# A merge of two branches: 18 in place of 12 of its 24 retention terms computed ahead of it

**Trace summary.** How to read it: one execution, slowest core, us unless ns; L and a number is a source line. 1 busy time by engine, 2 the same in 40 slices (tenths; PEclk the granted TensorE clock), 3 DMA queues, 4 the chain that set the end, 5 groups by cost and what they waited for, 6 DMA issues and landing times.

```text
span 1405.0 us, 21033 instructions; the slowest of 8 cores (1399.9 to 1405.0 us)
## 1 busy us (share of the span) xinstructions
PE 1218.7 (87%) x6889; PEld 622.8 (44%) x7009; DVE 585.3 (42%) x1297; ACT 521.6 (37%) x1045; POOL 94.6 (7%) x129
## 2 busy tenths in 40 slices
PE   1688999999998889884767777899989999999994
PEld 0233444444445555563534443344434444444442
DVE  2243112113255756663756575533672122111155
ACT  2453111111156666575555655421373111110022
POOL 1000000000000032122010000100000000000000
PEclk9999999999999999997977889999999999999997
DMA  9924995566246212430110101374130433122313
GB/s 172 199 73 71 165 158 80 83 98 109 39 97 182 53 36 49 83 61 20 35 38 10 38 24 28 61 202 95 31 61 1 81 70 60 22 42 43 61 53 127
DMA packets 20602, 105.63 MB, mean 75 GB/s; under 512 B 2066, under 2 KB 8466, under 8 KB 11922
## 3 DMA queue, kind: packets, MB, share of 16 engines
q0 software_dynamic: 11664, 77.63, 31.6%
q1 hardware_dynamic: 8834, 26.66, 5.5%
HBM read 161.98 MB, written 15.74 MB: 126 GB/s over the span
## 4 chain that ended last, share of the span: by engine, by line
PE 70%; DVE 11%; issue 7%; ACT 6%; DMA 4%; POOL 1%; DVEq 1%; ACTq 0%; another core or an unknown queue 0%; POOLq 0%
PE P L539 16%; PE P L545 15%; PE P L565 14%; PE P L995 7%; PE P L595 3%; DMA sb_adas<-w_ada 3%; PE P L582 2%; PE P L805 2%; PE P L1020 2%; PE P L833 1%; DVE sb_acc L1086 1%; ACT sb_xT L1865 1%; DMA sb_adal<-w_ada 1%; ACT sb_uT L1737 1%; PE P L823 1%
## 5 line engine op out<-in xcount | busy, mean ns | idle before, releaser
L539 PE MATMUL P<-sb_uT,sb_ring 128*128 128x512 bf16 x1028 | 251.1, 384 | 19.7 <-ACT sb_uT L1737 15.7
L545 PE MATMUL P<-sb_uT,sb_ring 128*128 128x512 bf16 x1037 | 249.3, 381 | 1.0
L1127 DVE TENSOR_TENSOR sb_hT<-sb_sa,P 128x512 bf16<-128x512 f32 x132 | 90.7, 687 | 363.2 <-PE P L545 338.4
L565 PE MATMUL P<-sb_hT,sb_ring 128*128 128x512 bf16 x1033 | 228.0, 379 | 1.2
L1765 ACT ACTIVATE sb_sa<-P 128x512 f32<-128x512 f32 x132 | 78.6, 596 | 337.1 <-PE P L539 337.0
L539 PEld LDWEIGHTS P<-sb_uT,sb_ring 128*128 128x128 bf16 x1056 | 103.2, 99 | 144.2 <-issue 25.6
L545 PEld LDWEIGHTS P<-sb_uT,sb_ring 128*128 128x128 bf16 x1056 | 104.0, 98 | 126.5 <-issue 3.5
L565 PEld LDWEIGHTS P<-sb_hT,sb_ring 128*128 128x128 bf16 x1056 | 103.0, 98 | 125.0 <-issue 2.3
L1719 ACT ACTIVATE sb_sq<-sb_xT 128x512 f32<-128x512 f32 x96 | 57.4, 623 | 167.7 <-DVE sb_xT L1134 72.2
L1134 DVE SCALAR_TENSOR_TENSOR sb_xT<-P,sb_modG,sb_xT 128x512 f32<-128x512 f32 x48 | 36.0, 751 | 138.7 <-PE P L565 138.7
L595 PE MATMUL P<-sb_ring,sb_uT 128*128 128x512 bf16 x362 | 88.7, 385 | 1.3 <-issue 0.2
(11 more groups left out here) (239 smaller groups left out, 1389.8 us busy)
## 6 DMA issues: line engine op xcount, KB each, us to landing
sb_ring<-w_ffn POOLq DMA_DIRECT2D x22, 1024.0 KB, 9.4
sb_adal<-w_ada POOLq DMA_DIRECT2D x14, 1024.0 KB, 13.6
sb_ring<-w_ffn POOLq DMA_DIRECT2D x16, 704.0 KB, 6.5
x_spill<-sb_xT SPq DMA_DIRECT2D x3, 2048.0 KB, 8.5
sb_xT<-x_spill SPq DMA_DIRECT2D x3, 2048.0 KB, 22.5
y<-sb_xT SPq DMA_DIRECT2D x6, 1024.0 KB, 3.9
sb_adas<-w_ada POOLq DMA_DIRECT2D x4, 1024.0 KB, 26.6
sb_xT<-x POOLq DMA_DIRECT2D x2, 2048.0 KB, 61.9
```

Source lines behind the costliest of these rows:

```text
L539: ins = e.matmul(out=P[pi][:], lhsT=v[:, kc, 0, q * 128:(q + 1) * 128], rhs=uT[:, kc, g_slice(g)], start=(kc == 0), stop=(kc == 7))
L545: ins = e.matmul(out=P[pi + 1][:], lhsT=v[:, kc, 1, q * 128:(q + 1) * 128], rhs=uT[:, kc, g_slice(g)], start=(kc == 0), stop=(kc == 7))
L565: ins = e.matmul(out=P[4 + k % 2][:], lhsT=v[:, f, :], rhs=hT[n][f][:, g_slice(g)], start=(f == 0), stop=(f == 21))
L1127: e.tensor_tensor(out=hT[n][2 * i + q][:, g_slice(g)], in0=sa[n][k % 2][:], in1=P[2 * (k % 2) + 1][:], op=ALU.mult).then_inc(*h_ready[n].a ...
```

**Timings so far.**

| what | value |
|---|---|
| time, median of 3 runs | 1403.4 us (1403.35 to 1404.75) |
| the profiled execution: time, span of its slowest core | 1406.49 us, 1405.0 us |
| spans of the 8 cores | 1399.9 to 1405.0 us |
| PE busy | 1218.7 us, 87% |
| DVE, ACT, POOL busy | 585.3, 521.6, 94.6 us (42%, 37%, 7%) |
| mean granted TensorE clock | 0.955 |
| chain of waits, by engine | PE 70%, DVE 11%, issue 7%, ACT 6%, DMA 4% |
| mLSTM heads and their rest | about 615 to 895 us of the span |
| merge | about 895 to 991 us |
| an early multiply on VectorE (L1621) | 12 times, 0.686 us (median) |

**Computes.**

```python
r = _head_norm(r_outs[0] + r_outs[1], p['ret_gn']) * jax.nn.silu(rg)        # retention, 4 heads
ret_branch = r.astype(dt) @ p['w_ret_up']                                   # 1024 -> 1024
hm = jax.nn.sigmoid(mo) * (m_outs[0] + m_outs[1])                           # mLSTM, 4 heads
m_branch = _head_norm(hm, p['m_gn']).astype(dt) @ p['w_m_up']               # 512 -> 1024
gates = jax.nn.sigmoid(bg).reshape(B, L, N_DIR, D_MODEL)                    # bg = u @ part of w_in, 1024 -> 2 x 1024
merged = gates[:, :, 0] * ret_branch + gates[:, :, 1] * m_branch
return merged.astype(dt) @ p['w_out']
```

**Modification.** The constant `EARLY` goes from 12 to 18. Heads 1, 2 and 3 of the mLSTM stage make one more early tile each: its gate behind the third projection, its term behind the fourth value projection. Behind the last head seven early tiles (11 to 17) stand in place of four, and the mLSTM gates of tiles 0 to 3 go behind them. The weights are cut anew (three slots each of `upA` and `upB`, two of `up`), the results of tiles 12 to 17 have buffers of their own, and the reload of the residual waits for the sum of tile 12 in place of 11. A tile has 28 matmuls in all; for tiles 12 to 17, 12 of them stay in the merge and 16 go ahead of it.

```diff
@@ -288,8 +288,8 @@
 
         FFN_FILLS = {n: [('w13', n, i) for i in range(11)] + [('w2', n, dc) for dc in range(8)] for n in (0, 2)}
         FILLS = (FFN_FILLS[0] + [(k, h) for h in H4 for k in ('rA', 'rB')]
-                 + [('mqv', 0), ('mqv', 1), ('upA', 0), ('mqv', 2), ('mqv', 3), ('upA', 1), ('upB', 0), ('upB', 1)]
-                 + [('up', dc) for dc in range(4, 8)]
+                 + [('mqv', 0), ('mqv', 1), ('upA', 0), ('mqv', 2), ('mqv', 3), ('upA', 1), ('upA', 2), ('upB', 0), ('upB', 1), ('upB', 2)]
+                 + [('up', dc) for dc in range(6, 8)]
                  + [('vo', i) for i in range(2)] + FFN_FILLS[2])
         FILL_NO = {k: i for i, k in enumerate(FILLS)}
         ring_full = [sig("ring_full%d" % s, FILLS[s::4], 16) for s in range(4)]
@@ -433,17 +433,20 @@
 
 
         DG = [(dc, g) for dc in range(8) for g in G3]
-        EARLY = 12
+        EARLY = 18
         early_ps = sig("early_ps", [(k, i) for k in range(EARLY) for i in 'gr'])
         early_g = sig("early_g", range(EARLY))
         early_r = sig("early_r", range(EARLY))
 
         PROJ = []
         for h in H4:
-            PROJ += [('x', h, 0, 0), ('vo', h, 0), ('x', h, 0, 1), ('vo', h, 1), ('x', h, 0, 2), ('vo', h, 2), ('x', h, 1, 0), ('vo', h, 3),
-                     ('x', h, 1, 1), ('x', h, 1, 2), ('x', h, 0, 3), ('vo', h, 4), ('g', 2 * h), ('x', h, 1, 3), ('vo', h, 5),
-                     ('r', 2 * h), ('g', 2 * h + 1), ('r', 2 * h + 1)]
-        PROJ += [(i, k) for k in range(8, EARLY) for i in 'gr'] + [('mg', k) for k in range(4)]
+            PROJ += [('x', h, 0, 0), ('vo', h, 0), ('x', h, 0, 1), ('vo', h, 1), ('x', h, 0, 2)]
+            PROJ += [('g', 3 * h - 1)] if h > 0 else []
+            PROJ += [('vo', h, 2), ('x', h, 1, 0), ('vo', h, 3)]
+            PROJ += [('r', 3 * h - 1)] if h > 0 else []
+            PROJ += [('x', h, 1, 1), ('x', h, 1, 2), ('x', h, 0, 3), ('vo', h, 4), ('g', 3 * h), ('x', h, 1, 3), ('vo', h, 5),
+                     ('r', 3 * h), ('g', 3 * h + 1), ('r', 3 * h + 1)]
+        PROJ += [(i, k) for k in range(11, EARLY) for i in 'gr'] + [('mg', k) for k in range(4)]
         PROJ_NO = {k: i for i, k in enumerate(PROJ)}
 
         def proj(*key):
@@ -462,8 +465,12 @@
 
         def early(k):
 
-            b = (16, 17, 18, 19, 20, 21, 22, 23, 15, 1, 2, 3)[k]
-            return xT[:, b // 8, b % 8, :]
+            if k < 13:
+                b = (16, 17, 18, 19, 20, 21, 22, 23, 15, 1, 2, 3, 4)[k]
+                return xT[:, b // 8, b % 8, :]
+
+            return (Wq[:, 0:4, :].rearrange("p a b -> p (a b)"), Wq[:, 4:8, :].rearrange("p a b -> p (a b)"), Mh[:].rearrange("p a b -> p (a b)"),
+                    consts[:, 384:896], consts[:, 896:1408])[k - 13]
 
         def gate_of(k, i):
 
@@ -926,10 +933,14 @@
                     pe_m_x(e, h, c, w)
                     pe_ret_rest(e, 3, at) if h == 0 else pe_m_rest(e, h - 1, at)
                     at += 1
+                    if h > 0 and (c, w) == (0, 2):
+                        pe_early_g(e, 3 * h - 1)
                     if 3 * c + w < 4:
                         pe_m_vo(e, h, 3 * c + w)
                         pe_ret_rest(e, 3, at) if h == 0 else pe_m_rest(e, h - 1, at)
                         at += 1
+                        if h > 0 and (c, w) == (1, 0):
+                            pe_early_r(e, 3 * h - 1)
             if h == 0:
                 for at in (11, 12, 13):
                     pe_ret_rest(e, 3, at)
@@ -938,7 +949,7 @@
             pe_m_x(e, h, 0, 3)
             pe_m_vo(e, h, 4)
             pe_m_t(e, h, 0)
-            pe_early_g(e, 2 * h)
+            pe_early_g(e, 3 * h)
             pe_m_sc(e, h, 0)
             pe_m_cl(e, h, 0)
             pe_m_x(e, h, 1, 3)
@@ -946,39 +957,45 @@
             pe_m_cl(e, h, 1)
             pe_m_vo(e, h, 5)
             pe_m_cl(e, h, 2)
-            pe_early_r(e, 2 * h)
-            pe_early_g(e, 2 * h + 1)
+            pe_early_r(e, 3 * h)
+            pe_early_g(e, 3 * h + 1)
             if h > 0:
                 pe_m_hm(e, h - 1, 0)
             pe_m_t(e, h, 1)
             pe_m_cl(e, h, 3)
-            pe_early_r(e, 2 * h + 1)
+            pe_early_r(e, 3 * h + 1)
             if h > 0:
                 pe_m_hm(e, h - 1, 1)
 
         def pe_m_c(e):
-            pe_early_g(e, 8)
+            pe_early_g(e, 11)
             pe_m_rest(e, 3, 0)
-            pe_early_r(e, 8)
+            pe_early_r(e, 11)
             pe_m_rest(e, 3, 1)
-            pe_early_g(e, 9)
+            pe_early_g(e, 12)
             pe_m_rest(e, 3, 2)
-            pe_early_r(e, 9)
+            pe_early_r(e, 12)
             pe_m_rest(e, 3, 3)
-            pe_early_g(e, 10)
+            pe_early_g(e, 13)
             pe_m_rest(e, 3, 4)
-            pe_early_r(e, 10)
+            pe_early_r(e, 13)
             pe_m_rest(e, 3, 5)
-            pe_early_g(e, 11)
+            pe_early_g(e, 14)
             pe_m_rest(e, 3, 6)
-            pe_early_r(e, 11)
+            pe_early_r(e, 14)
+            pe_early_g(e, 15)
             pe_m_rest(e, 3, 7)
+            pe_early_r(e, 15)
+            pe_early_g(e, 16)
+            pe_m_rest(e, 3, 8)
+            pe_early_r(e, 16)
+            pe_early_g(e, 17)
+            pe_m_rest(e, 3, 9)
+            pe_early_r(e, 17)
             pe_merge_mm(e, 0, 'mg', pe_proj(e, 'mg', 0))
-            pe_m_rest(e, 3, 8)
             pe_merge_mm(e, 1, 'mg', pe_proj(e, 'mg', 1))
-            pe_m_rest(e, 3, 9)
+            pe_m_hm(e, 3, 0)
             pe_merge_mm(e, 2, 'mg', pe_proj(e, 'mg', 2))
-            pe_m_hm(e, 3, 0)
             pe_merge_mm(e, 3, 'mg', pe_proj(e, 'mg', 3))
             pe_m_hm(e, 3, 1)
 
@@ -1013,7 +1030,8 @@
                     if dc == 0:
                         e.wait_ge(*mg_ready.after((21 + g, 'sum')))
                         if g == 0:
-                            e.wait_ge(*sig_ready.after((22, 'mg')))
+
+                            e.wait_ge(*sig_ready.after((23 if MERGE_NO[(23, 'rg')] % 8 == 4 else 22, 'mg')))
                     if k >= 2:
                         e.wait_ge(*xo_ready.after(GD[k - 2]))
                     for kc in range(8):
@@ -1601,6 +1619,8 @@
                 dve_m_rest(e, h - 1, 6)
             else:
                 dve_ret_rest(e, 3, 6)
+            if h > 0:
+                dve_early(e, 3 * h - 1)
             dve_m_conv(e, h, 1, 1)
             if h > 0:
                 dve_m_rest(e, h - 1, 7)
@@ -1637,15 +1657,15 @@
             dve_m_wcol(e, h, 1)
             if h > 0:
                 dve_m_rest(e, h - 1, 9)
-            dve_early(e, 2 * h)
+            dve_early(e, 3 * h)
             dve_m_s(e, h, 3)
-            dve_early(e, 2 * h + 1)
+            dve_early(e, 3 * h + 1)
 
         def dve_m_c(e):
             for at in range(10):
                 dve_m_rest(e, 3, at)
-                if at in (1, 3, 5, 7):
-                    dve_early(e, 8 + at // 2)
+                if at in (1, 3, 5, 6, 7, 8, 9):
+                    dve_early(e, (1, 3, 5, 6, 7, 8, 9).index(at) + 11)
 
         def dve_merge(e):
             for k, (dc, g) in enumerate(DG):
@@ -2043,6 +2063,9 @@
             e.wait_ge(*rec_ready.after((h, j)))
             if h > 0 and j in (0, 4):
                 e.wait_ge(*m_norm.after((h - 1, 7 if j == 0 else 11)))
+            elif j == 0:
+                e.wait_ge(*osr_out[0].end())
+                e.wait_ge(*osr_out[1].end())
             for s, t in enumerate(PAIRS[j]):
                 ins = e.activation(out=hac[:, t, :], in_=nd[k % 2][:, s, 0:128], func=AF.Identity, scale=rec[k % 2][:, s, 0:1])
             ins.then_inc(*h1_ready.at((h, j)))
@@ -2191,19 +2216,17 @@
             act_m_rest(e, 2, 14)
             for at in range(15):
                 act_m_rest(e, 3, at)
-                if at in (0, 2, 4, 6):
-                    act_early(e, 8 + at // 2)
-                elif at in (8, 9):
-                    act_merge_gate(e, at - 8, 'mg')
-                elif at in (11, 13):
-                    act_merge_gate(e, 2 + (at - 11) // 2, 'mg')
+                if at in (0, 2, 4, 6, 7, 8, 9):
+                    act_early(e, (0, 2, 4, 6, 7, 8, 9).index(at) + 11)
+                if at in (10, 11, 13, 14):
+                    act_merge_gate(e, (10, 11, 13, 14).index(at), 'mg')
 
         def act_merge_gate(e, k, i):
             e.wait_ge(*mg_ps.after((k, i)))
             if k < 4:
                 e.wait_ge(*msilu_ready.end())
             else:
-                free = k - 4 if k < EARLY else {EARLY: EARLY - 3, EARLY + 1: EARLY - 1}.get(k, k - 2)
+                free = k - 4 if k < EARLY else max(k - 2, EARLY - 1)
                 e.wait_ge(*mg_ready.after((free, 'sum')))
             bank = proj('mg', k) if k < 4 else mg_bank(k, i)
             e.activation(out=gate_of(k, i)[:], in_=bank[:], func=AF.Tanh, scale=0.5).then_inc(*sig_ready.at((k, i)))
@@ -2357,14 +2380,15 @@
                 elif h == 1:
                     pool_fill(e, ('upA', 1), w_upA[1])
```

(29 more changed lines are left out.)

**Forecast.** TensorE was taken to bound the merge, but not the kernel before it. Merge -20.7, heads +5 and the rest behind the last head +7 sum to -8.7 us, so 1394.7 us, range 1388.0 to 1400.5 us.

**Effect.** Run time stayed within half a per cent, down by 0.35%.

| | before | after |
|---|---|---|
| time, median of 6 runs | 1403.69 us (1403.35 to 1404.75) | 1399.18 us (1396.18 to 1400.77) |
| ratio | | 0.9965, interval 0.9952 to 0.9977 |
| profiled execution: time, span | 1406.49, 1405.0 us | 1396.18, 1394.6 us |
| spans of the cores in it | 1399.9 to 1405.0 us | 1390.3 to 1394.6 us |

The kernel is 4.5 us faster. The profiled execution of before, at 1406.49 us, lies above all six timed ones, and that of after is the fastest of its own six, so the two spans differ by more (10.4 us) than the times do. From the page of after: span; busy time by engine; the chain of waits by engine.

The account below looks back on a forecast made before the run.

Parts of the forecast that it names:

- The merge loses 20.7 us: In the merge, bound by TensorE: six tiles of 3.45 us leave it and shorten it in full, 20.7 us.
- The heads cost 5 us: In the three heads: a new gate where PE is nearly full and a new term cost 1.7 us each head.
- That clock gain: In the third head, clock 0.82: filled gaps could keep the clock higher, worth a few microseconds more, the range's low end.
- The stretch behind the last head costs 7 us: Behind the last head: three more tiles, 10.4 us of work against 11.5 us free, not all hidden, cost 7 us.
- the last steps come 5 to 7 us later: Behind the last head: steps 8 and 9 come behind more groups, some 5 to 7 us later.
- the longest idle time, 4.95 us ahead of the transposes, only moves with step 9: Behind the last head: the 4.95 us idle before 888.50 moves with step 9 rather than being filled.
- The three banks as the way to slower: Heads and rest: PSUM banks tie early groups to VectorE's order, costing 15 + 10 us; 1408 us, chance 0.07 for slower.

**Why the prediction was right in direction and too high in size.**

**The cause.** The change gained 4.5 us (1403.7 to 1399.2 us, ratio 0.9965) because the merge, which is TensorE at full rate, lost 20.7 us, while what went ahead of it found too little free time. Of the six tiles moved, the three put into the mLSTM heads gave most of their 10.4 us: with these alone the kernel also measured 0.9965 of before, and the mean of its cores fell by 7.3 us. The three put behind the last head gave less than nothing: with these alone it measured 1.0017, since the stretch there grew from 39.1 to 52.3 us, 13.2 us for 10.4 us of matmuls.

The forecast was 8.7 us less, 1394.7 us, in a range of 1388.0 to 1400.5 us. The measured 1399.2 us lies in it near its upper end, and partly by luck: the stretch behind the last head cost 6.2 us more than forecast and the heads 3.1 us less; with the heads at their forecast cost the time would have left the range.

**The merge loses 20.7 us: right.** 96.5 us became 75.8 us, as six tiles at 3.45 us each say.

**The heads cost 5 us: too much, 1.9 us measured.** Heads 1 to 3 took 175.8 us before and 177.7 us after (178.5 in a second profiled execution, 179.4 with the heads' part alone). A gate in front of a nearly full stretch was thought to push all behind it; it pushed little. Two things in the trace go with that, and no run separates them: part of the work fell into a wait (TensorE's wait of 3.05 us for ScalarE in head 2 became 2.11 us on core 0), and the filled stretch was granted more clock. The two parts of head 2, core 0, before

```profile
739.80:771.10 31.30, 22.59 (x178) 15.57 (x176) 22.21 (x69) 16.68 (x46) 1.91 (x2) 0.82 0.04 10
771.10:798.50 27.40, 20.35 (x120) 11.37 (x121) 14.51 (x45) 17.24 (x40) 1.27 (x2) 0.83 0.02 6
```

and after (clock is the number behind POOL's):

```profile
734.40:765.80 31.40, 24.10 (x193) 16.51 (x191) 22.75 (x69) 17.26 (x47) 1.91 (x2) 0.95 0.04 10
765.80:795.10 29.30, 21.76 (x122) 12.22 (x122) 14.65 (x46) 17.32 (x40) 2.37 (x4) 0.77 0.36 68
```

The first part holds eight gate and eight term matmuls more in about the same 31.3 us, at a clock of 0.95 in place of 0.82. The second part, at 0.77 in place of 0.83, gave some of it back. That clock gain was named as a possibility only. And it was not had everywhere: on cores 2, 3 and 6 the first part of head 2 took 33.9 to 34.0 us at a clock of 0.88, where before it took 31.1 to 32.0 us on every core. The new term (L840) behind nearly the same wait, on core 0 and then on core 3:

```profile
755.17 0.22 PE L867 MATMUL P<-sb_m_wv,sb_m_kmtok 128*128 128x130 bf16 x1 [2.11 <-ACT sb_m_Cpb L2049]
755.29 1.89 PE L840 MATMUL P<-sb_rT,sb_ring 128*128 128x512 bf16 x8
```

```profile
752.68 0.22 PE L867 MATMUL P<-sb_m_wv,sb_m_kmtok 128*128 128x130 bf16 x1 [2.13 <-ACT sb_m_Cpb L2049]
752.81 3.22 PE L840 MATMUL P<-sb_rT,sb_ring 128*128 128x512 bf16 x8
```

**The stretch behind the last head costs 7 us: the step that failed, 13.2 us measured.** The last head's remaining work is cut into numbered steps between the early groups, and its norm, with the transposes of the norm's result, needs the last one, step 9. The prediction had two parts. The first, that the last steps come 5 to 7 us later: step 9 began 25.5 us into the stretch before (881.20) and 33.9 us after (887.72), so 8.4 us later. The second, that the longest idle time, 4.95 us ahead of the transposes, only moves with step 9, so nothing was put behind it: but from step 9 to the first transpose it was 7.3 us before and 12.0 us after. Step 9's first matmul before, in PE's timeline (after, it is at 887.72):

```profile
881.20 0.22 PE L860 MATMUL P<-sb_m_wv,sb_m_kmtok 128*128 128x130 bf16 x1
```

That second piece, 4.7 us, is a loop through three engines' orders. ScalarE's tanh of tile 16's gate (the first `sb_consts` row) and VectorE's multiply of tile 16 free two of the three banks. Both stood in their engine's program behind operations that need TensorE's step 9:

```profile
888.32 0.67 ACT L2059 ACTIVATE sb_m_nd<-P 128x260 f32<-128x260 f32 x2 [4.20 <-PE P L887]
889.56 0.69 ACT L2070 ACTIVATE sb_xT<-sb_m_nd,sb_m_rec 128x128 f32<-128x128 f32 x2 [0.57 <-DVE sb_m_rec L1521]
890.16 0.57 ACT L2187 ACTIVATE sb_consts<-P 128x512 f32<-128x512 f32 x1
```

```profile
893.67 0.49 DVE L1536 BATCH_NORM_STATS2 sb_m_bn<-sb_xT 128x6 f32<-128x128 f32 x2
894.26 0.25 DVE L1542 BATCH_NORM_AGGREGATE sb_m_mv<-sb_m_bn 128x2 f32<-128x6 f32 x2
894.46 0.69 DVE L1641 SCALAR_TENSOR_TENSOR sb_consts<-sb_consts,P 128x512 f32<-128x512 f32 x1
```

TensorE's last early term wants the bank that the tanh reads: it waited 2.54 us, started at 890.88 and then ran mostly at half clock, 3.39 us for 8 matmuls in place of 1.89. TensorE's first mLSTM gate wants the bank that the multiply reads, and starts at 895.40, 0.9 us after the multiply does. TensorE's program has two such gates before the transposes. And ScalarE, between its norms, has the tanh of the first:

```profile
891.70 1.64 ACT L2077 ACTIVATE sb_m_hbf<-sb_xT,sb_m_nm,sb_m_rs 128x128 bf16<-128x128 f32 x4
897.44 0.60 ACT L2232 ACTIVATE sb_ycv<-P 128x512 f32<-128x512 f32 x1 [4.11 <-PE P L1012]
897.94 1.64 ACT L2077 ACTIVATE sb_m_hbf<-sb_xT,sb_m_nm,sb_m_rs 128x128 bf16<-128x128 f32 x4
```

It sat idle for 4.11 us until that gate had ended, with four of the eight norms that the first transposes need behind it in its queue. TensorE's own order alone would have put the transposes behind the second gate, only some 0.7 us earlier than they came (they waited 0.70 us). The Trainium skill, in PSUM — Partial Sum Buffer, section Engine vs sequencer instructions, says that the queues of ScalarE and VectorE are strictly first in, first out; the trace agrees, by these 4.11 us. With the tanh and the multiplies of tiles 16 and 17 placed ahead of the head's last steps, step 9 came as late as with the change (34.0 us into the stretch), but the first transpose 7.2 us behind it and not 12.0: the 4.95 us of idle time were then filled but for 1.37 us. The stretch fell to 47.7 us and the kernel to 1393.8 us (0.9929 of before). So it is shown that the order of these four operations made the second piece; which of them is enough is not, since they were moved together.

The first piece, 8.4 us, stays with either order. 5.2 us of it are plain matmuls, for 13 groups of 8 stand ahead of step 9 in place of 10. The waits there of over a microsecond sum to 7.5 us (2.10, 2.38, 1.69 and 1.28) in place of 4.7 us (2.31 and 2.37), 2.8 us more. That the three banks make these waits is read from the trace only: each ends with the tanh or the multiply that reads the bank. No run with a fourth bank was made.

**The three banks as the way to slower: half seen.** The rival said that the early groups, tied to VectorE's order by their banks, would cost the heads 15 us and the rest behind them 10 us, more than the merge gives. The heads cost 1.9 us, not 15; the rest cost 13.2 us, more than the rival's 10, and that part alone is a slowdown (1.0017).

**The sum.** -20.7 (merge) + 1.9 (heads) + 13.2 (rest) - 0.4 (head 0) - 0.3 (output projection) is -6.3 us; on a second chip the mean of the cores was 5.3 us lower, and the 1.0 us between the two stays open. The time, which is the slowest core's, fell by less, since the slowest stands 3.5 us above the mean in place of 2.6 us. This last term was not in the prediction at all. It came with the heads' part: with that alone the slowest core stood 4.3 us above the mean, with the part behind the last head alone 2.4 us, as before. That the two lengths of head 2 seen above spread the cores is likely and was not tested. Of the 4.2 us between -8.7 and -4.5 us, the stretch behind the last head makes +6.2, the heads -3.1, and the slowest core about +0.9.

**What to carry to other kernels.**

Idle time of an engine in a stretch is not room for that much more work: it is free only where the work is ready in the hole and nothing behind it waits for it. Here 11.5 us of idle TensorE took in 10.4 us of matmuls and still had 13.6 us idle afterwards, while three tiles of the same size spread one by one over the heads cost 2 to 4 us in all. When work is moved ahead into a stage with few rotating banks, place the small operation that frees each bank in its own engine's queue right where its input is ready, ahead of the long chain of the stage, and let no operation that is wanted late stand in a queue before one that is wanted early; moving four such operations together was worth as much as the whole change (some 5 us).

**What the runs showed of the hardware.**

A short idle time can cost more than itself. With the heads' part alone TensorE idled 4.95 us, ran transposes and then 8 matmuls in 3.48 us (1.2 GHz), idled 1.95 us more, and the merge's first 16 matmuls of 128x512 took 5.30 us in place of 3.61 us; that added 1.7 us to the merge on all eight cores (87.8 against 86.1 us). In the kernel before, with 4.95 us and then only 1.47 us of idle time at the same places, the merge began at full clock (11 matmuls in 2.53 us). With the change, the term at 890.88, after 2.54 us idle, took 3.39 us for 8 matmuls where 1.89 us is usual, while the groups after 2.10 and 2.38 us idle ran at full clock; and the same term of head 2, after 2.11 and 2.13 us idle on two cores, took 1.89 us on one and 3.22 us on the other. Which of them runs slow is therefore not read from the idle time just before it alone.

At full clock a group of 8 matmuls of 512 columns starts 1.72 to 1.73 us after the one before. The Trainium skill, in TensorE: Matmul & The Clock Gate, section Back-to-back issue gap, has N / 2.4 + 2.5 ns for one matmul by itself; as an estimate that is 8 x 215.8 ns = 1.73 us, and the trace agrees. The same section of the Trainium skill gives about 131 ns for each in a sustained stream at N = 512; the groups here, which are such a stream, do not show that, with 1.73 / 8 = 0.216 us each.
